# Masking own-block keys of attention in a copy of their values, and not in the exponential's bias

**Profiler page.** One profiled execution on the slowest core, in us unless ns is written; L12 is line 12 of the kernel. 1 busy time (PEld: TensorE's weight loads), 2 busy tenths in 40 slices (PEclk: granted clock), 3 DMA queues, 4 the chain that ended last, 5 costly groups with the idle time before them and its releaser, 6 DMA issues.

```text
span 934.0 us, 16401 instructions; the slowest of 8 cores (925.9 to 934.0 us)
## 1 busy us (share of the span) xinstructions
PE 872.3 (93%) x5862; PEld 477.8 (51%) x5862; DVE 377.4 (40%) x679; ACT 422.6 (45%) x734; POOL 40.7 (4%) x77
## 2 busy tenths in 40 slices
PE   2799999999999979999999997988999999999995
PEld 0347555555444654455555564443465555554455
DVE  0256522222115457717756473447522122111247
ACT  4043422222225656866888885776621111112332
POOL 3000000000000020000000000000000000000000
PEclk9999999999999999999999998999999999999998
DMA  9987787865801098256020229140074603540013
GB/s 186 183 191 108 130 125 123 148 111 97 132 0 45 3 155 172 80 102 125 2 46 2 47 36 156 37 78 14 0 136 92 124 13 63 102 85 1 23 68 136
DMA packets 19855, 81.17 MB, mean 87 GB/s; under 512 B 4160, under 2 KB 6592, under 8 KB 12992
## 3 DMA queue, kind: packets, MB, share of 16 engines
q0 software_dynamic: 12512, 68.23, 42.3%
q1 hardware_dynamic: 6864, 11.50, 3.4%
q10 hardware_dynamic: 400, 0.39, 0.1%
HBM read 132.60 MB, written 10.49 MB: 153 GB/s over the span
## 4 chain that ended last, share of the span: by engine, by line
PE 82%; DMA 5%; ACT 5%; DVE 4%; issue 3%; POOL 0%; DVEq 0%; ACTq 0%; POOLq 0%
PE ps L604 23%; PE ps L507 20%; PE ps L489 9%; PE ps L479 9%; PE ps L783 5%; PE ps L752 4%; DMA ring<-wmod 3%; PE ps L677 3%; PE ps L767 3%; DMA ring<-wv 2%; PE ps L436 2%; PE ps L698 1%; ACT R L1127 1%; DVE SC L1250 1%; ACT R L887 1%
## 5 line engine op out<-in xcount | busy, mean ns | idle before, releaser
L604 PE MATMUL ps<-R,ring 128*128 128x512 bf16 (+1 forms) x1248 | 230.1, 343 | 0.0
L507 PE MATMUL ps<-R,ring 128*128 128x512 bf16 (+2 forms) x1056 | 199.6, 351 | 6.3 <-DMA ring<-up 4.7
L604 PEld LDWEIGHTS ps<-R,ring 128*128 128x128 bf16 x1248 | 121.6, 98 | 103.5 <-issue 0.2
L507 PEld LDWEIGHTS ps<-R,ring 128*128 128x128 bf16 x1056 | 104.1, 99 | 95.6 <-issue 12.1
L479 PE MATMUL ps<-R,ring 128*128 128x512 bf16 (+1 forms) x528 | 107.5, 344 | 3.7 <-ACT R L887 3.5
L489 PE MATMUL ps<-R,ring 128*128 128x512 bf16 (+1 forms) x528 | 107.0, 345 | 0.0
L970 ACT ACTIVATE SC<-ps 128x512 bf16<-128x512 f32 (+1 forms) x72 | 37.7, 524 | 130.8 <-PE ps L604 124.9
L942 ACT ACTIVATE SC<-ps 128x512 f32<-128x512 f32 (+1 forms) x66 | 34.6, 525 | 129.4 <-PE ps L479 124.8
L1357 DVE TENSOR_TENSOR R<-ps,SC 128x512 bf16<-128x512 f32 (+1 forms) x66 | 39.8, 602 | 131.9 <-PE ps L489 122.6
L479 PEld LDWEIGHTS ps<-R,ring 128*128 128x128 bf16 x528 | 51.3, 98 | 48.6 <-issue 5.8
L489 PEld LDWEIGHTS ps<-R,ring 128*128 128x128 bf16 x528 | 51.8, 98 | 44.2 <-issue 1.3
(11 more groups left out here) (140 smaller groups left out, 738.0 us busy)
## 6 DMA issues: line engine op xcount, KB each, us to landing
ring<-up POOLq DMA_DIRECT2D x22, 1024.0 KB, 13.3
ring<-wmod POOLq DMA_DIRECT2D x18, 1024.0 KB, 14.9
ring<-dn POOLq DMA_DIRECT2D x8, 1408.0 KB, 11.7
yT<-xTs SPq DMA_DIRECT2D x17, 256.0 KB, 2.1
xTs<-xT POOLq DMA_DIRECT2D x4, 1024.0 KB, 27.2
ring<-wc POOLq DMA_DIRECT2D x4, 768.0 KB, 18.4
vout<-R SPq DMA_DIRECT2D x10, 256.0 KB, 3.0
kT<-R SPq DMA_DIRECT2D x8, 256.0 KB, 3.6
```

What stands on the lines that cost most here:

```text
L507: return e.matmul(bank(3 * half + q % 3, 258 if ext else NB[b]), lhsT=w[:, k, col:col + 128], rhs=uE[:, k, :] if ext else uB[b][:, k, :], ...
L604: mm = e.matmul(bank(g % 3, n), lhsT=w[:, k, col:col + 128], rhs=rhs[b][:, k, :], start=(k == 0), stop=(k == nk - 1))
```

**Starting point.**

| stretch (us) | length | TensorE | VectorE | ScalarE | clock |
|---|---|---|---|---|---|
| 427 to 447 | 20 | 18.60 | 15.55 | 16.49 | 1.00 |
| 447 to 481 | 34 | 32.43 | 22.71 | 30.09 | 1.00 |
| 481 to 515 | 34 | 32.65 | 20.51 | 29.41 | 1.00 |
| 515 to 549 | 34 | 33.27 | 17.07 | 30.00 | 1.00 |
| 549 to 580 | 31 | 26.05 | 15.57 | 21.26 | 0.89 |

**Task.**

```python
def diff_attention(q, k, v, lam):
    ...
        s = jnp.einsum('bqhid,bkhid->bhiqk', qblk, k).astype(jnp.float32) * scale
        p = jax.nn.softmax(s, axis=-1)
        pd = (p[:, :, 0] - lam * p[:, :, 1]).astype(v.dtype)
        return jnp.einsum('bhqk,bkhe->bqhe', pd, v)
...
    if ctx_k is None:
        k_all, v_all = k, v
    else:
        ...
        k_all = jnp.concatenate([ctx_k.reshape(N, L, N_HEADS, 2, HEAD_DIM), k_lat], axis=1)
        v_all = jnp.concatenate([ctx_v, v], axis=1)
    o = diff_attention(q, k_all, v_all, lam)
```

**Modification.** For each unit of a 512-block VectorE makes a copy of the values of the block's own 512 keys (with the column of ones), times a flag: 0 on the cores with prompts, 1 on those with a sample. The own-block step then takes one exponential over all 1024 columns, with the bias of the half of the queries that these keys belong to; products for the other half of the queries take the values from the flagged copy. The copies for the first two such units are made at the start of VectorE's attention part, later ones two units ahead, behind the accumulator copy at a unit's end.

```diff
+        VM = [[bf(R2, o, o + 130).rearrange("p (t e) -> p t e", t=2) for o in pair]
+              for pair in ((11848, 11978), (12108, 13880))]
+        vflag = small[:, 156:157]
...
                     elif ci // 4 == b:
-                        steps.append((un, b, h, ci, 12, 128 * ci, ci, [ci * 4 + 2 * b, ci * 4 + 2 * b + 1]))
+                        steps.append((un, b, h, ci, 12, 128 * ci, ci, [ci * 4 + ci // 2]))
...
                         at = 512 * m + 256 * cc + 128 * t_
+                        other = b < 2 and ci < 8 and ci // 4 == b and t_ // 2 != ci // 2 % 2
+                        if b < 2 and ci == 4 * b and i == 0:
+                            e.wait_ge(DV.sem, DV["vm", un, 1])
                         mm = e.matmul(bank(4 + i // 3, 129, 129 * (i % 3)), lhsT=PT[:, n % 3, at:at + 128],
-                                      rhs=Vaug[:, vt + cc, h, 0:129], start=first and opens,
+                                      rhs=VM[un % 2][ci // 2 % 2][:, ci % 2, 0:129] if other else Vaug[:, vt + cc, h, 0:129], start=first and opens,
...
-                if b == 2:
-                    ex = e.activation(out=PT[:, n % 3, :], in_=ps[:, 1024 * (n % 2):1024 * (n % 2) + 1024], func=AF.Exp,
-                                      bias=biasAll[:, 36:37], scale=0.125)
-                elif len(bcols) == 1:
-                    ex = e.activation(out=PT[:, n % 3, :], in_=ps[:, 1024 * (n % 2):1024 * (n % 2) + 1024], func=AF.Exp,
-                                      bias=biasAll[:, bcols[0]:bcols[0] + 1], scale=0.125)
-                else:
-                    for hf in range(2):
...
-                        ex = e.activation(out=dst, in_=src, func=AF.Exp, bias=biasAll[:, bcols[hf]:bcols[hf] + 1], scale=0.125)
+                ex = e.activation(out=PT[:, n % 3, :], in_=ps[:, 1024 * (n % 2):1024 * (n % 2) + 1024], func=AF.Exp,
+                                  bias=biasAll[:, bcols[0]:bcols[0] + 1], scale=0.125)
...
+                e.tensor_scalar(out=vflag, in0=cflag, scalar1=-1.0, scalar2=1.0, op0=ALU.mult,
+                                op1=ALU.add).then_inc(DV.sem, DV("vflag"))
...
+            def values_of_other(un):
+                b, h = aunits[un]
+                e.wait_ge(AC.sem, AC["v", 9])
+                for i in range(2):
+                    t0 = 4 * b + 2 * i
+                    e.tensor_scalar(out=VM[un % 2][i][:, :, 0:129], in0=Vaug[:, t0:t0 + 2, h, 0:129], scalar1=vflag,
+                                    scalar2=None, op0=ALU.mult).then_inc(DV.sem, DV("vm", un, i))
...
+                values_of_other(2)
+                values_of_other(3)
                 todo = []
                 for n in range(NT3):
                     if n < NS and ends[steps[n][0]] == n:
                         o_copy(steps[n][0], n)
+                        if 2 <= steps[n][0] <= LAST - 2:
+                            values_of_other(steps[n][0] + 2)
```

More of the change, by code:

```diff
@@ L1122, in exp_step @@
                     e.wait_ge(MM.sem, MM["pv", n - 3])
-                if b == 2:
-                    ex = e.activation(out=PT[:, n % 3, :], in_=ps[:, 1024 * (n % 2):1024 * (n % 2) + 1024], func=AF.Exp,
-                                      bias=biasAll[:, 36:37], scale=0.125)
-                elif len(bcols) == 1:
-                    ex = e.activation(out=PT[:, n % 3, :], in_=ps[:, 1024 * (n % 2):1024 * (n % 2) + 1024], func=AF.Exp,
-                                      bias=biasAll[:, bcols[0]:bcols[0] + 1], scale=0.125)
-                else:
-                    for hf in range(2):
-                        src = ps[:, 1024 * (n % 2):1024 * (n % 2) + 1024].rearrange("p (m t) -> p m t", m=2)[:, :, 256 * hf:256 * hf + 256]
-                        dst = PT[:, n % 3, :].rearrange("p (m t) -> p m t", m=2)[:, :, 256 * hf:256 * hf + 256]
-                        ex = e.activation(out=dst, in_=src, func=AF.Exp, bias=biasAll[:, bcols[hf]:bcols[hf] + 1], scale=0.125)
+                ex = e.activation(out=PT[:, n % 3, :], in_=ps[:, 1024 * (n % 2):1024 * (n % 2) + 1024], func=AF.Exp,
+                                  bias=biasAll[:, bcols[0]:bcols[0] + 1], scale=0.125)
                 ex.then_inc(AC.sem, AC("exp", n))
```

**Forecast.** The prediction took TensorE's order of work to set attention's end, with ScalarE late only now and then. From 933.5 us it took 2.0 us gained and added 0.8 us for multiplications: 932.3 us, range 930.3 to 934.4 us.

**After the run.** About level: a run takes 0.24% more time than it did.

The changed kernel is slower: 936.61 us (median of 16 runs) against 933.62 us, and in the comparison of undisturbed runs, which the medians are not limited to, the ratio is 1.0024, 95% interval 1.0015 to 1.0033, about 2.2 us. The prediction was 932.3 us with a range of 930.3 to 934.4 us.

The account below looks back on a forecast made before the run.

Parts of the forecast that it names:

- the clock behind a longer wait: At the first accumulator copy: the prediction added about 0.8 us to the path and had no term for TensorE's clock.
- the gain: In attention's own-block steps and last unit: shorter exponentials give back an estimated 1.5 to 2.5 us, booked as 2.0 us.
- The step that put 0.8 us on the path: Ahead of the first accumulator copy: four multiplications, 1.2 us, partly taken by VectorE's idle 0.43 us, leave about 0.8 us.
- 8.3 us of ScalarE time: In 32 own-block steps: one exponential of 1114 ns replaces two of 687 ns, saving 260 ns a step.
- The feared way to a slower kernel: At all eight units' ends: two multiplications delay closing by 0.6 us, 4.8 us in all, about 936.5 us; slower outcome 0.11.

**Why the prediction was wrong.**

The forecast was a gain of 2.0 us from shorter exponentials, less 0.8 us for multiplications at the start of attention, 932.3 us in all. Two steps failed: the clock behind a longer wait was put at nothing, and the gain was put at three times its size. Instead the kernel became 0.24% slower (ratio 1.0024, interval 1.0015 to 1.0033).

**The main cause** is four small VectorE multiplications that stand ahead of the first accumulator copy, in which VectorE takes a unit's sums out of PSUM. TensorE's value products of the next unit wait for that copy: 0.90 us before, 1.69 us with the change on the slowest core. TensorE's granted clock then falls from 1.00 to 0.50 (from 2.4 to 1.2 GHz) for a while on all eight cores; before, on none. Put alone into the old kernel, with nothing reading their result, these four operations make it 0.26% slower (936.98 us, ratio 1.0026, interval 1.0011 to 1.0040) and TensorE's way from attention's first score product to its last convolution product 1.90 us longer (mean of the eight cores). Moved behind the accumulator copies in the changed kernel, they leave neither the long wait nor the low clock, and the loss is gone (934.09 us, ratio 1.0000, interval 0.9989 to 1.0012).

**The wait was sized right, partly by luck.** The step that put 0.8 us on the path came out: 1.69 - 0.90 = 0.79 us. But it took 1.2 us of work and let 0.43 us of idle time on VectorE absorb a part. The four delayed the copy by 0.8 us, starting 0.2 us apart, and the idle time absorbed nothing. It was no slack: in the kernel before, seven waits of VectorE that lasted 21 ns each lie in it, and it stands in the changed kernel as well (0.44 us), ahead of the multiplications.

**The step that failed** first is the one that ended the cost there, as if a wait on TensorE cost its own length. The clock behind it costs about 1.1 us more (1.90 - 0.79). A kernel with two of the four multiplications at the start shows it by itself: seven cores wait 1.27 to 1.30 us and one 1.41 us, five of the eight then fall to the low clock, and those take 0.95 us longer than the other three to the last convolution product. Why these five fell and not the others isn't shown. The low stretch is worth 1.7 us of full clock on each core, and only about 1.1 us of that reach the last convolution product; that waits of TensorE for other engines hide the rest is argued, not tested. The Trainium skill, "TensorE: Matmul & The Clock Gate", section "What's actually happening", says that the clock is either halved or full and that TensorE's own recent activity decides between them; the trace agrees, with 0.50 inside the stretch, 1.00 outside, and a lengthened wait ahead of it.

**The second step that failed is the gain, about three times too large.** Wide exponentials alone, with no copies of values at all and so without the mask for the other half of the queries, gained 0.66 us to the last convolution product and no measurable time (ratio 0.9997, interval 0.9987 to 1.0008), not the 2.0 us forecast. Three things in the traces bear on it. First, 8.3 us of ScalarE time came from two durations of 687 ns against one of 1114 ns, but adjoining exponentials overlap: a pair took 1.23 us and a wide one 1.08 us on average, 0.15 us a step, 4.8 us in 32 steps. The Trainium skill, "ScalarE: Activation LUTs", section "What ACT_TABLE_LOAD costs", says that ACTIVATEs back to back overlap by about 93 ns; the trace agrees, as two of 687 ns ended 1.26 us after the first began, an overlap of about 0.11 us. Second, ScalarE's idle time ahead of exponentials rose from 15.1 to 18.7 us with the wide ones: it now waits for scores. Third, TensorE's waits for exponentials, out of which the gain should have come, did not shrink: up to the last convolution product a core has eight of them, 1.9 us in all before and 2.3 us with the wide exponentials alone (means over the cores). Before, each of the eight was, on every core, for an exponential that was wide already; seven stand in steps without a convolution part. The prediction had said that part of the waits would stay, and still booked 2.0 us. The 0.66 us show as score products that start earlier, not as a shorter wait, and what they came from isn't shown.

**It took both.** With the gain alone put right, the forecast's sum would be 933.6 us (933.5 - 0.66 + 0.8), with the clock alone 933.4 us (933.5 - 2.0 + 0.8 + 1.1), both inside its range. With both it is 934.7 us, above the 934.4 us at which the range ended.

**The feared way to a slower kernel** (the multiplications at each unit's end pushing the closing chain back, 4.8 us) did not come: with all sixteen multiplications behind accumulator copies the way to the last convolution product was 0.59 us longer than with none, and the time that of the kernel before. Its sum was off besides: it charged 0.6 us at eight unit ends, but the change puts multiplications at six, which makes 3.6 us, and 933.5 - 2.0 + 4.8 is 936.3 and not 936.5. That the changed kernel's median of 936.61 us lies near that figure is chance; the loss came at the start and by another way. Non-zero exponentials in place of zeros did not lower the clock at the start of attention either: with all multiplications moved behind accumulator copies, and with wide exponentials alone, it stayed at 1.00 there on every core.

**What stays open.** To the last convolution product the changed kernel loses 1.44 us, near the 1.90 - 0.66 = 1.24 us of the two parts alone. The measured time says about 2.2 us, with an interval from 1.4 to 3.1 us. The two profiled executions show no further loss behind that point: from there to the end of the span a core takes about 376.3 us on average in both, and the slowest cores' spans differ by 1.0 us (934.0 and 935.0 us). They are one execution of each kernel, so whether the rest is scatter isn't settled.

**What to carry to other kernels.**

New work on an idle engine is cheap only where nobody waits behind it: before placing it, look for the next operation of that engine that TensorE waits for, and put the work after it. Where TensorE already waits at a place, the row of the granted clock behind that wait tells whether a little more of it would be paid twice; here 0.8 us of wait cost 1.9 us of TensorE's way. A saving on an engine that mostly waits for TensorE should be sized by the waits that disappear, and taken from the span of adjoining instructions, not from the sum of their durations.

**What the runs showed of the hardware.**

- The same wait did not lead to the same clock on every core. Behind a first wait of 0.88 to 1.02 us no core fell to the low clock (three kernels, eight cores each), behind 1.27 to 1.41 us five of eight did, behind 1.67 to 2.04 us all (two kernels, eight cores each). Among the cores that waited 1.27 to 1.30 us in one execution of one program, four fell and three didn't.
- Adjoining exponentials of 687 ns took 1.26 us for two and 2.42 us for four; wide ones of 1113 ns took 2.12 us for two.
- A VectorE multiplication of 128x258 bf16 took 285 ns, and four in a row 0.88 us.
- Seven waits in a row that lasted 21 ns each in the trace stand in 0.43 us in which VectorE was idle.
